# Norm scale and shift applied per partition on the transposed side, plain feature order, and half of the first output projection placed in the softmax stage

## The diff under test

`h` is now only `x * rstd`, half of it made by ScalarE and half by VectorE, in plain feature order. Scale and shift are columns, one number for each partition: `mod_cols` folds the partial sums with the modulation already on partitions, and they are applied when the transposed `h`, a gathered group or an extra block is taken out of PSUM, one instruction for each chunk of 128 features. The gain of the mLSTM output norm is applied in the same way. Half of layer 0's output projection (the convolution's four chunks) is issued before the transposes of the probabilities. The transposes and router logits of token tile 0 are issued inside and right after the output projection. The gate rows come straight from the partial sums and the bias, by four matmuls over 128 and 24 partitions instead of two over 32. At the start `x` is loaded ahead of the constants, and the norms' 512 KB loads are gone. Pieces 2 and 3 of layer 1's modulation move behind the router's logits.

```diff
+            def mod_cols(s):
                 pe.wait_ge(part_copied, s + 1)
-                if s:
-                    pe.wait_ge(modr_ready, s)
-                    ins = mm(bank[1][:, :], fold_all, modp[s], start=True, stop=True)
...
+                for b in range(4):
+                    last = mm(bank[1][:, 32 * b:32 * b + 32], modp[s][:, P * b:P * b + P], fold, start=True, stop=True)
...
             def spread_gate(l, w, banks):
...
                 for n in range(2):
-                    ins = spread(12 * l + 2 * (3 * w + 2) + n, 2 + n, banks[n])
+                    row = 12 * l + 2 * (3 * w + 2) + n
+                    mm(bank[banks[n]][:, :], fold[:, row:row + 1].to_broadcast([P, P]), modp[s], start=True, stop=False)
+                    ins = mm(bank[banks[n]][:, :], ident[0:24, row:row + 1].to_broadcast([24, P]), brow, start=False, stop=True)
...
+            def out_tile(l, t, n, ks):
+                w, used = landed(("out", l, n, 0))
+                for k in ks:
+                    last = mm(bank[mix_banks[l][t][n]][:, :], yT[:, k, t * P:(t + 1) * P], w[:, k, :],
+                              start=(k == 0 if l else k == 4), stop=(k == KC - 1 if l else k == 3))
...
             def out_proj(l):
-                spread_gate(l, 0, (2, 3))
+                spread_gate(l, 0, mix_gate_banks[l])
                 for t in range(NT):
                     pe.wait_ge(yt_act, NT * l + t + 1)
...
                     for n in range(2):
-                        for k in range(KC):
-                            last = mm(bank[4 + 2 * t + n][:, :], yT[:, k, t * P:(t + 1) * P], w[n][:, k, :],
...
-                    if t == 0:
-                        spread_scale(2 * l + 1)
-                pe.wait_ge(gv_act, 2 * l + 1)
-                spread_shift(2 * l + 1)
+                        out_tile(l, t, n, range(KC) if l else range(4)).then_inc(outp_done, 1)
+                        if t == 1 and n == 0:
+                            transpose_h(2 * l + 1, 0)
+                router_logits(l, 0)
...
                 mod_pieces(0, range(9, 12), False, True)
+                pe.wait_ge(yconv_ready, 1)
                 for t in range(NT):
+                    pe.wait_ge(logit_read, 6 + 2 * t)
+                    for n in range(2):
+                        out_tile(l, t, n, range(4, KC))
                     pe.wait_ge(probs_ready, t + 1)
...
             pe.wait_ge(cact_ready, 1)
-            mod_pieces(0, range(4), True, True)
-            mod_rows()
-            pe.wait_ge(modr_ready, 1)
-            spread_scale(0)
-            spread_shift(0)
+            mod_pieces(0, range(3), True, False)
+            for t in range(NT):
+                transpose_h(0, t)
+            mod_pieces(0, range(3, 4), False, True)
+            mod_cols(0)
...
-                mod_pieces(1, range(4) if l == 0 else range(10, 12), True, l == 1)
-                transpose_h(2 * l + 1)
+                mod_pieces(1, range(2) if l == 0 else range(10, 12), True, l == 1)
+                transpose_h(2 * l + 1, 1)
...
+            def modulate(dst, src, q, k):
+                return nc.scalar.activation(dst, src, ACT.Identity, scale=scale_col(q)[:, k:k + 1], bias=shift_col(q)[:, k:k + 1])
...
-                    copy(XG[:, c0:c0 + n, :], bank[b][:, 0:n * GRP].rearrange("p (k s) -> p k s", k=n)).then_inc(group_ready[l], 1)
+                    for k in range(n):
+                        ins = modulate(XG[:, c0 + k, :], bank[b][:, GRP * k:GRP * k + GRP], 2 * l + 1, c0 + k)
...
-                            copy(XT, bank[4][:, 0:KC * BLK].rearrange("p (k s) -> p k s", k=KC)).then_inc(extra_xt[l], 1)
+                            for k in range(KC):
+                                ins = modulate(XT[:, k, :], bank[4][:, BLK * k:BLK * k + BLK], 2 * l + 1, k)
...
-            act.dma_start(cact, c[0].rearrange("(p k) -> p k", k=KC)).then_inc(c_in, 16)
+            act.dma_start(cact, c).then_inc(c_in, 16)
+            for t in range(NT):
+                act.dma_start(xs[:, t, :], x[0, t * P:(t + 1) * P, :]).then_inc(x_in, 16)
             act.dma_start(cst[:, :], consts).then_inc(const_in, 16)
             act.dma_start(brow, ada_b.rearrange("l (r n) -> (l r) n", n=512)).then_inc(brow_in, 16)
-            for t in range(NT):
-                act.dma_start(xs[:, t, :], x[0, t * P:(t + 1) * P, :]).then_inc(x_in, 16)
...
             def norm_tile(q, t):
                 dve.wait_ge(std_done, NT * q + t + 1)
-                step(v.reciprocal(rstd[:, t:t + 1], rstd[:, t:t + 1]))
-                hv = h[:, t, :, :].rearrange("q k p -> q p k")
-                ins = v.scalar_tensor_tensor(out=hv, in0=xs[:, t, :].rearrange("q (p k) -> q p k", k=KC), scalar=rstd[:, t:t + 1],
-                                             in1=gam[:, :].rearrange("q (p k) -> q p k", k=KC), op0=ALU.mult, op1=ALU.mult)
...
-                    ins = v.tensor_tensor(hn, hn, bank[shift_banks[q][n]][:, :].rearrange("q (p k) -> q p k", k=KC), ALU.add)
-                ins.then_inc(h_ready, 1)
+                v.reciprocal(rstd[:, t:t + 1], rstd[:, t:t + 1]).then_inc(rstd_ready, 1)
+                dve.wait_ge(rstd_ready, NT * q + t + 1)
+                v.tensor_scalar(h[:, t, 0:4, :], xk[:, t, 0:4, :], rstd[:, t:t + 1], None, ALU.mult).then_inc(h_dve, 1)
+            def modulate_ht(q, t):
...
+                for k in range(4, KC):
+                    ins = v.tensor_scalar(hT[:, k, t * P:(t + 1) * P], bank[ht_banks[q][t][1]][:, P * (k - 4):P * (k - 3)],
+                                          scale_col(q)[:, k:k + 1], shift_col(q)[:, k:k + 1], ALU.mult, ALU.add)
```

More of the change, by code:

```diff
@@ L115, in decoder_kernel @@
         hTb = sb("hTb", [P, KC * SEQ])
-        modr = sb("modr", [P, 512])
-        gam = sb("gam", [P, D])
+        spare = sb("spare", [P, 512])
+        brow = spare[0:24, :]
+        modp2 = [sb(f"modp{i}", [P, 512]) for i in range(2)]
+        modc = sb("modc", [P, 88])
+        colp = sb("colp", [P, 88 + 40])
         cst = sb("cst", [P, NCONST])
@@ L122, in decoder_kernel, with shift_col, scale_col @@
         RD = sb("RD", [P, 3072])
-        modp = [RC[:, 0:512]] * 4 + [hTb[:, 0:512], RC[:, 0:512]]
+        modp = [modp2[s][:, :] for s in (0, 1, 0, 1, 1, 1)]
+        bias_col = colp[:, 0:88]
+        gain_col = colp[:, 88:128].rearrange("p (q k) -> p q k", q=5)
+        def shift_col(q):
+            return modc[:, 24 * q:24 * q + 8]
+        def scale_col(q):
+            return modc[:, 24 * q + 8:24 * q + 16]
         cz = sb("cz", [P, BLK * KC + 23])
@@ L131, in decoder_kernel @@
         h = hbuf[:, :, :].rearrange("q t (k p) -> q t k p", k=KC)
+        xk = xs[:, :, :].rearrange("q t (k p) -> q t k p", k=KC)
         ident = cst[:, C_IDENT:C_IDENT + P]
-        ones = cst[:, C_ONES:C_ONES + P]
-        fold_all = cst[:, C_FOLD:C_FOLD + P]
-        fold = fold_all[:, 0:BLK]
+        one = cst[:, C_ONE:C_ONE + 1]
+        ones = one.to_broadcast([P, P])
+        fold = cst[:, C_FOLD:C_FOLD + BLK]
         tri_le = cst[:, C_LE:C_LE + P]
@@ L427, in _ @@
             pool.dma_start(bgate, gate_bias).then_inc(param_in, 16)
-            gi = 0
             for l in range(DEPTH):
[L430 to L438, removed]
                 if l:
@@ L466, in mod_pieces @@
                 for j in js:
-                    if (layer, j) in ((0, 2), (0, 3)):
+                    if (layer, j) in ((0, 1), (0, 2), (0, 3)):
                         pe.wait_ge(const_in, 16)
@@ L515, in spread_shift @@
[L515 to L524, removed]
-                    ins = spread(12 * l + 2 * (3 * w + 2) + n, 2 + n, banks[n])
+                for b in range(4):
+                    last = mm(bank[1][:, 32 * b:32 * b + 32], modp[s][:, P * b:P * b + P], fold, start=True, stop=True)
+                    if b == 0:
+                        behind(last)
@@ L532, in router_logits, with transpose_h @@
                 for k in range(KC):
-                    last = mm(bank[5][:, 36 * t:36 * t + 36], hT[:, k, t * P:(t + 1) * P], rw[:, k, :],
+                    last = mm(bank[1][:, 36 * t:36 * t + 36], hT[:, k, t * P:(t + 1) * P], rw[:, k, :],
                               start=(k == 0), stop=(k == KC - 1))
+                    if k == 0:
+                        behind(last)
                 if t == NT - 1:
                     last.then_inc(rlog_done, 1)
-            def transpose_h(q):
-                for t in range(NT):
[L540 to L546, removed]
-            def out_proj(l):
-                pe.wait_ge(modr_ready, (2, 5)[l])
-                spread_gate(l, 0, (2, 3))
-                w, used = zip(*[landed(("out", l, n, 0)) for n in range(2)])
-                if l == 0:
-                    pe.wait_ge(yconv_ready, 1)
+            def transpose_h(q, t):
+                pe.wait_ge(h_act, NT * q + t + 1)
+                pe.wait_ge(h_dve, NT * q + t + 1)
+                for g in range(2):
+                    for j in range(4):
```

(146 more changed lines are left out.)

134 lines of the change are left out of this document (49 added, 85 removed).

## The program it belongs to

```python
for l in range(DEPTH):                                   # DEPTH = 2
    mod = silu(c) @ ada_w[l] + ada_b[l]                  # 1024 -> 6 * 1024
    sh1, sc1, g1, sh2, sc2, g2 = split(mod, 6)
    h = rms_norm(x, norm_mix[l]) * (1 + sc1) + sh1
    y = (hybrid_mixer, mlstm_mixer)[l](h, ...)           # ends in  concat(...) @ w_out
    x = x + g1 * y
    h = rms_norm(x, norm_ffn[l]) * (1 + sc2) + sh2
    x = x + g2 * hier_moe(h, ...)                        # groups, top 2 of 32 experts, 1024 -> 512 -> 1024
```

## The kernel as it stood

| | |
|---|---|
| time, median of 3 runs | 1369.28 us |
| profiled execution: its own time, its span | 1369.08 us, 1367.2 us |
| TensorE matmul busy | 1054.8 us (77%) |
| VectorE, ScalarE busy | 396.4 us (29%), 190.7 us (14%) |
| HBM read | 490.29 MB, 359 GB/s over the span |
| chain that ended last, by engine | DMA 43%, PE 42%, DVE 8%, issue 5%, ACT 2% |

### One profiled run, no edit

How to read it: one execution, slowest core, us unless ns; L and a number is a source line. 1 busy time by engine, 2 the same in 40 slices (tenths; PEclk the granted TensorE clock), 3 DMA queues, 4 the chain that set the end, 5 groups by cost and what they waited for, 6 DMA issues and landing times.

```text
span 1367.2 us, 26192 instructions
## 1 busy us (share of the span) xinstructions
PE 1054.8 (77%) x10613; PEld 632.5 (46%) x10614; DVE 396.4 (29%) x1146; ACT 190.7 (14%) x391; POOL 6.7 (0%) x16
## 2 busy tenths in 40 slices
PE   4799898697887657469679999899976666656665
PEld 1368435364554324336347544566643334324332
DVE  0347626222212212112150242722322212212213
ACT  1012212111211001001020321221110111001100
POOL 0000000000000000000000000000000000000000
PEclk9799898999999988789889999699997888898887
DMA  9966849899999999999997326448799999999995
GB/s 391 421 235 238 334 158 383 365 428 429 429 429 429 428 427 428 425 426 428 427 424 290 141 81 247 185 186 347 316 429 429 428 429 429 428 428 428 429 427 241
DMA packets 35530, 492.14 MB, mean 360 GB/s; under 512 B 4160, under 2 KB 4348, under 8 KB 5908
## 3 DMA queue, kind: packets, MB, share of 16 engines
q1 hardware_dynamic: 33840, 486.39, 85.0%
q0 software_dynamic: 1024, 3.26, 0.6%
q10 hardware_dynamic: 612, 1.70, 0.3%
HBM read 490.29 MB, written 1.05 MB: 359 GB/s over the span
## 4 chain that ended last, share of the span: by engine, by line
DMA 43%; PE 42%; DVE 8%; issue 5%; ACT 2%; SPq 0%; DVEq 0%; ACTq 0%
DMA ring<-in_moe_gu 41%; PE bank L820 12%; PE bankacc L577 4%; PE bank L560 4%; PE bank L841 4%; PE bankacc L589 3%; PE bank L577 3%; PE bank L795 2%; DMA ring<-in_ada_w 2%; PE bank L805 1%; PE bank L589 1%; DVE hbuf L1199 1%; PE bankacc L812 1%; PE bank L533 1%; DVE hbuf L1189 1%
## 5 line engine op out<-in xcount | busy, mean ns | idle before, releaser
L820 PE MATMUL bank<-ring,hTb 128*32 128x256 f32 x4096 | 302.1, 445 | 208.1 <-DMA ring<-in_moe_gu 138.1
L820 PEld LDWEIGHTS bank<-ring,hTb 128*32 128x32 f32 x4096 | 145.5, 124 | 334.5 <-DMA ring<-in_moe_gu 161.4
L1516 DVE TENSOR_TENSOR RA<-RA,bank 128x128 f32<-128x128 f32 x71 | 27.2, 383 | 491.5 <-ACT RA L1099 491.5
L841 PE MATMUL bank<-ring,RA 128*32 128x256 f32 x2272 | 145.3, 398 | 29.7 <-DMA ring<-in_moe_w_down 24.7
L841 PEld LDWEIGHTS bank<-ring,RA 128*32 128x32 f32 x2272 | 74.5, 113 | 87.2 <-DMA ring<-in_moe_w_down 33.7
L1528 DVE SCALAR_TENSOR_TENSOR RA<-RB,small 128x256 f32<-128x256 f32 x71 | 34.4, 485 | 212.4 <-PE bank L841 212.4
L812 PE MATMUL bankacc<-RB,RA 32*128 32x256 f32 x1168 | 89.9, 424 | 2.0 <-DVE RA L1531 2.0
L795 PE MATMUL bank<-hTb,hbuf 128*128 128x96 f32 x704 | 86.8, 283 | 4.4 <-DVE hTb L1474 4.4
L795 PEld LDWEIGHTS bank<-hTb,hbuf 128*128 128x128 f32 x704 | 83.2, 197 | 12.4 <-issue 7.0
L1099 ACT ACTIVATE RA<-bank 128x128 f32<-128x128 f32 x71 | 19.7, 277 | 468.5 <-PE bank L820 468.5
L812 PEld LDWEIGHTS bankacc<-RB,RA 32*128 32x128 f32 x1168 | 57.0, 200 | 41.7 <-issue 39.0
(11 more groups left out here) (292 smaller groups left out, 836.7 us busy)
## 6 DMA issues: line engine op xcount, KB each, us to landing
ring<-in_moe_gu SPq DMA_DIRECT2D x128, 2048.0 KB, 39.6
ring<-in_moe_w_down SPq DMA_DIRECT2D x64, 2048.0 KB, 38.6
ring<-in_ada_w SPq DMA_DIRECT2D x24, 2048.0 KB, 15.1
ring<-in_in_w SPq DMA_DIRECT2D x11, 2048.0 KB, 30.1
ring<-in_out_w SPq DMA_DIRECT2D x4, 2048.0 KB, 8.9
gam<-in_norms POOLq DMA_DIRECT2D x5, 512.0 KB, 11.6
xs<-in_x ACTq DMA_DIRECT2D x2, 512.0 KB, 25.0
out_x<-xs SPq DMA_DIRECT2D x2, 512.0 KB, 2.6
```

Source lines behind the costliest of these rows:

```text
L820: last = mm(bank[5][32 * j:32 * j + 32, 0:2 * P], tokens[:, KC // 2 * i + k, :], w[i][:, :, k, P * j:P * j + P], start=(i + k == 0), stop= ...
L841: last = mm(bank[6][32 * j:32 * j + 32, 0:256], HID[:, f, :], w[2][:, f, 256 * j:256 * j + 256], start=(f == 0), stop=(f == FC - 1))
L1516: v.tensor_tensor(HP.rearrange("p (k i) -> p k i", k=FC), SIL.rearrange(split, k=FC), bank[5][:, P:2 * P].rearrange(split, k=FC), ALU.mult ...
```

## Timing with the edit

New time over old: 1.0957, so slower.

The changed kernel takes 1504.59 us (median of 4 runs, 1502.09 to 1508.42), the kernel before 1375.6 us in the same comparison (4 runs, 1369.18 to 1391.94): ratio 1.0957, 95% interval 1.0878 to 1.1036. The profiled execution has a span of 1499.6 us. The forecast was 1353 us.

The account below looks back on a forecast made before the run. Transfers set the end in both expert stages, so what shortens the serial stages ahead brings it forward. Terms: -5 - 10 - 2 - 5 + 6 = -16 us, giving 1353 us, range 1342 to 1364.

Parts of the forecast that it names:

- the end is set by the transfers in both expert stages: Both expert stages: DMA sets the end, so shortening the serial stages ahead brings the transfers and the end forward; 16 us net.
- The start: Before the first projection: norm and shift passes go under the modulation pieces, start near 44 us instead of 49.3, 5 us gained.
- The constants at 31 us: Slower case at the start: constants land only at 31 us, first projection 2 us later; with other losses, about 1371 us.
- Layer 0 up to its first expert: Layer 0 before its experts: half the projection in the softmax stage, norm, transposes and half the router hidden; 10 us gained.
- Into layer 1: Passage from layer 0 into layer 1: two pieces of TensorE work cover the norm already; 2 us gained.
- Layer 1's mixer: Layer 1's mixer end: norm and half the router, 3.6 us, under the projection, less the slower gate; 5 us gained.
- Extra blocks: Expert stages: eight instructions replace each copy, 1.3 us more; one block late in layer 0, four early in layer 1, 6 us lost.

## Afterwards

### Why the prediction was wrong

The kernel was forecast at 1353 us and took 1505 us. The main cause lies in no operation that the change adds or moves. The change put 28 more TensorE instructions ahead of layer 0's expert loop; the loop of 1678 instructions, untouched, now lies over eight blocks of 256 instructions instead of seven, and its code is fetched anew in each turn: nine packets of 16 KB, 22 us of standing in a turn of 54 us. Layer 0's expert stage grew from 449 to 588 us. With 226 idle instructions put ahead, so that by the count the loop lies over seven blocks again, the changed kernel took 0.9963 of the time of the kernel before (1356 us in the profiled execution, 1354 to 1387 over ten); with 28 put ahead of the kernel before, which holds nothing of the change, that one took 1496 us; with 160 put ahead of the changed kernel, layer 0's stage took 442 us and the loss sat in layer 1's, 603 us instead of 481. That moving the code makes and removes the loss is shown by these runs; that the reason is the count of blocks is inferred from the packets and the places.

**The failed step: the end is set by the transfers in both expert stages, so only what lies ahead of them counts.** It took the loop's own pace as given and priced the 28 added instructions ahead of it at nothing. In layer 0 TensorE needed 54 us a turn and more, where nine slots of 2 MB at 428 GB/s need 44 (an estimate from these two figures); the ring filled, and the transfers paused: 335 GB/s in that stage where it had been 423. The granted clock fell too, to 0.79 in that stage from 0.89, with the pauses between the matmuls. The profile before held the warning: nine code packets in one turn near 580 us, with waits of 11.8, 4.2 and 5.3 us for nothing that the profile shows. The prediction did not mention them.

**The start: 5 us gained because the norm goes under the modulation pieces, less the wait for the constants.** The mechanism was right, the size was not. The first projection began at 48.3 us instead of 49.3. The constants, now behind `x` in their queue, landed at 28.1 us instead of 16.6 us, and three pieces, six warm-up matmuls and the transposes had to follow them. The chain after shows it:

```profile
2.16 25.97 DMA cst<-in_consts
28.17 3.78 PE bankacc L473 x4
31.95 1.85 PE bankacc L481 x16
```

So the start gave 1 us and not 5. The constants at 31 us, which the prediction named as a way to a later start, did not come about.

**Layer 0 up to its first expert: 10 us gained.** The size came out. From the first projection to the first expert it was 195.4 us before and 184.1 us after (185.8 us with the loop put back in place). Half of the projection ran in the softmax stage, two times 7.06 us, and tile 0's norm under the rest.

**Into layer 1: 2 us.** From the last residual to the first wide matmul group of layer 1 it was 10.4 us before and 9.1 us after in the kernel with the loop in place: 1.3 us.

**Layer 1's mixer: 5 us.** From that group to the expert blocks, at the gathering of the first extra block, it was 181.2 us before and 175.6 us after: 5.6 us, so this term came out too.

**Extra blocks: 6 us lost in all.** Mis-sized. Each of the eight instructions took 390 ns, not 0.2 us, so that TensorE waited about 1.9 us more for a block (2.45 us from the gather's end to the next matmul, 0.55 before), and the 64 matmul records behind that wait took 5.35 us instead of 3.70. The second cost goes with the clock: over these matmuls the granted clock was 0.68, and 1.00 before; with one copy in place of the eight instructions the 64 records took 3.70 us again. The chain at the first extra block of layer 1, before and after:

```profile
891.63 3.51 PE bank L805 x32
895.69 3.70 PE bank L820 x64
```

```profile
1012.39 3.50 PE bank L789 x32
1016.20 2.00 ACT RA L951 x7
1018.34 5.35 PE bank L804 x64
```

The same 64 records by stretch, with the columns named above, before and after; the granted clock is the third number from the end:

```profile
895.70:899.40 3.70, 3.70 (x68) 2.16 (x70) 0.00 (x0) 1.14 (x1) 0.00 (x0) 1.00 0.02 4
```

```profile
1018.30:1023.70 5.40, 5.37 (x68) 2.63 (x72) 0.00 (x0) 1.19 (x1) 0.00 (x0) 0.68 0.01 3
```

Over layer 1's four extra blocks (64 records each) busy time and idle time before them went from 17.9 and 2.1 us to 22.5 and 9.6 us, 12.1 us in all where the forecast had 6 with layer 0's late block:

```profile
L820 PE MATMUL bank<-ring,RA 128*32 128x256 f32 x256 | 17.9, 441 | 2.1 <-ACT RA L943 2.1
```

```profile
L804 PE MATMUL bank<-ring,RA 128*32 128x256 f32 x256 | 22.5, 529 | 9.6 <-ACT RA L951 9.6
```

Of this 1.9 us lie ahead of layer 1's stage, which became 9.9 us longer; with one copy instead it was 471.1 us again. Over the whole kernel the timed runs put the per-chunk instructions at about 16 us, roughly (ratios 0.9963 with them and 0.9848 without, on two chips).

So with the loop in place the change is worth 0.4% (ratio 0.9963; its interval, 0.99 to 1.0027, includes 1), some 5 us where 16 were forecast. The traces say where: the stages ahead of the experts give 17.6 us instead of 22 (1.1, 9.6, 1.3 and 5.6), and the extra blocks take back 12 instead of 6. Both errors go the same way. That the profiled execution with the loop in place, 1356 us, lies near the forecast of 1353 us is luck: 7 us of it are in layer 0's stage (441.9 beside 449.3 us), where the profiled execution of the kernel before had one turn of fetches, from which on its chain of waits holds no transfer up to the stage's end.

### What to carry to other kernels

A loop of runtime turns has a size and a place in instructions, and here its place alone cost 125 us: count the loop's instructions, look at where it begins in its engine's code, and look for "issue" waits in its middle and for code packets in each turn. If a small edit ahead of a long loop changes the pace inside it, move the loop by some idle instructions before judging the edit; better, by the count though not tried here, shorten the loop by a block so that its place no longer matters. One instruction for each chunk instead of one for eight must be priced by the engine's time for the same form of operands, not by its smallest instruction.

### What the runs showed of the hardware

- TensorE's code came in packets of 16,384 bytes. A loop of 1678 instructions that by the count lies over seven such blocks ran for 290 us without one packet in the kernel before (278 to 568 us) and for 376 us in the changed kernel moved by 226 places (270 to 646 us); over eight, nine packets came in each turn after the first: its eight blocks and, it seems, the one behind them. The Trainium skill, "Advanced Engine Details and Errata", section ISA Cache, gives TensorE 128 KB in lines of 16 KB, which by division would be eight lines (an estimate): seven blocks and one fetched ahead would just fit, which is how the runs came out. It also says that there are only 2 lines; with two, the loop could not have run without packets, and the measurement decides. "Runtime: NRT & Kernel Launch", section Instruction fetch mechanics, in the Trainium skill has the prefetch purely sequential, with no instruction cache that gains by locality; the loop that ran without packets shows otherwise, and the measurement decides.
- The loops ran fast from the places 1, 4, 29, 34, 44, 110 and 112 of a block and slowly from 140 and 194. The step lies between 112 and 140; that it lies at 114, where an eighth block begins, fits but was not narrowed down.
- The code seems to begin 42 to 45 places further on than the compiled file. This was inferred from two traces and fits the six programs; it was not measured directly.
- A loop over seven blocks isn't safe either. The trace before has one turn, its first packets at 568 us, in which the blocks come anew, with waits of 11.8, 4.2 and 5.3 us; the trace with 226 places has none, and the profiled execution with 226 places and one copy has two such turns. What sets them off is open. They may be a part of why the kernel before ranges from 1360 to 1392 us on one chip; that was not tested.
- The granted clock of the 64 matmul records behind TensorE's pause of 2.45 us was 0.68; behind a pause of 0.55 us at the same point it was 1.00. The length of the pause alone does not settle it: with one copy, the 64 records of the next extra block took 5.39 us behind a pause as short.
- An activation with a scale and a bias from a column took 390 ns for 128x32 and 442 ns for 128x96; a plain copy of 128x256 took 383 ns. The Trainium skill, "ScalarE: Activation LUTs", section What ACT_TABLE_LOAD costs, gives 186 ns and 0.833 ns an element, and some 93 ns more for each operand that is a column; worked out for two columns that is an estimate of 399 ns at 32 elements and 452 ns at 96, and the trace agrees within 3%.
